# Forming the PEER product-key score sums with TensorE matmuls instead of GpSimd broadcast adds

### What is the reference?

```python
q = (xf @ w_q).reshape(t, PEER_HEADS, 2, PEER_HALF)          # 8 heads, 2 x 128
s = jnp.einsum("thcd,ckd->thck", q, sub_keys)                # 128 keys for each half
s1, i1 = lax.top_k(s[:, :, 0], PEER_TOPK)                    # 16
s2, i2 = lax.top_k(s[:, :, 1], PEER_TOPK)
cand = s1[..., :, None] + s2[..., None, :]
top_s, pos = lax.top_k(cand.reshape(t, 8, 256), PEER_TOPK)
gate = jax.nn.softmax(top_s, axis=-1)
...
hk = einsum("td,tkd->tk", xk, u_tab[ek]); act = gelu(hk) * gate; out = einsum("tk,tkd->td", act, v_tab[ek])
```

### What does the change do?

The GpSimd add and its three buffers go. In its place TensorE forms each sum in PSUM, 128 columns (one first sub-key, all second sub-keys) at a time, by two matmuls into the same columns: the second-half query with the second sub-keys, then the first-half query with one first sub-key repeated 128 times. That repeated operand, `K1rep`, is written by VectorE once for each slice. A slice and head needs 8 such pairs, in two banks; two pairs of banks alternate. ScalarE and VectorE read the sums from PSUM, in two instructions of 512 columns each instead of one of 1,024. `P.I` records an instruction with what it reads (R) and writes (W), from which the waits follow.

```diff
--- before.py
+++ after.py
@@ -1016,7 +1016,7 @@
     zs = P.psb([128, 8], F32)
     NQ = 16
     RQ = 128 // NQ
-    At = [P.psb([128, RQ, 128], F32) for _ in range(3)]
+    K1rep = [P.psb([128, RQ, 128], BF16) for _ in range(2)]
     Et = [P.psb([128, RQ, 128], F32) for _ in range(3)]
     GhB = [P.psb([128, RQ, 128], BF16) for _ in range(3)]
     git = 0
@@ -1058,25 +1058,35 @@
             P.I("dve", "tensor_tensor", out=c0[:npart, h:h + 1], in0=c0[:npart, h:h + 1], in1=zs[:npart, h:h + 1], op=ALU.subtract,
                  R=[("c0", h), ("zs", h)], W=[("c0", h)])
         for qi in range(NQ):
+            kr = K1rep[qi % 2]
+            P.I("dve", "tensor_copy", out=kr[:], in_=kTs[:, 0, qi * RQ:(qi + 1) * RQ, None].to_broadcast([128, RQ, 128]), R=["kTs"], W=[("K1rep", qi % 2)])
             for h in range(8):
                 sl = git % 3
-                A = At[sl]
                 E = Et[sl]
                 gsl = git % 3
+                ab = git % 2
                 git += 1
                 G_ = GhB[gsl]
-                s1 = s_sb[:npart, 2 * h, qi * RQ:(qi + 1) * RQ]
-                s2 = s_sb[:npart, 2 * h + 1, :]
-                P.I("pool", "tensor_tensor", out=A[:npart], in0=s1[:, :, None].to_broadcast([npart, RQ, 128]),
-                    in1=s2[:, None, :].to_broadcast([npart, RQ, 128]), op=ALU.add, R=[("s_sb", h // 2)], W=[("At", sl)])
-                P.I("act", "activation", out=E[:npart], in_=A[:npart], func=AF.Exp, bias=c0[:npart, h:h + 1], scale=1.0,
-                    R=[("At", sl), ("c0", h)], W=[("Et", sl)])
-                P.I("dve", "scalar_tensor_tensor", out=G_[:npart], in0=A[:npart], scalar=thr[:npart, h:h + 1], in1=E[:npart], op0=ALU.is_ge, op1=ALU.mult,
-                    R=[("At", sl), ("Et", sl), ("thr", h)], W=[("GhB", gsl)])
+                banks = [SBK[0], SBK[1]] if ab == 0 else [OB[0], OB[1]]
+                bnames = [("SC", 0), ("SC", 1)] if ab == 0 else [("SC", 2), ("SC", 3)]
+                for a_ in range(RQ):
+                    bk = banks[a_ // 4]
+                    col = (a_ % 4) * 128
+                    P.I("pe", "matmul", bk[:npart, col:col + 128], lhsT=qTp[:, 2 * h + 1, tb * 128:tb * 128 + npart], rhs=kTs[:, 1, :], start=True, stop=False,
+                        R=["qTp", "kTs"], W=[bnames[a_ // 4]])
+                    P.I("pe", "matmul", bk[:npart, col:col + 128], lhsT=qTp[:, 2 * h, tb * 128:tb * 128 + npart], rhs=kr[:, a_, :], start=False, stop=True,
+                        R=["qTp", ("K1rep", qi % 2)], W=[bnames[a_ // 4]])
+                Ef = E[:npart].rearrange("p a b -> p (a b)")
                 gflat = G_[:npart].rearrange("p a b -> p (a b)")
                 for half in range(2):
+                    P.I("act", "activation", out=Ef[:, half * 512:(half + 1) * 512], in_=banks[half][:npart, :], func=AF.Exp, bias=c0[:npart, h:h + 1], scale=1.0,
+                        R=[bnames[half], ("c0", h)], W=[("Et", sl, half)])
+                    P.I("dve", "scalar_tensor_tensor", out=gflat[:, half * 512:(half + 1) * 512], in0=banks[half][:npart, :], scalar=thr[:npart, h:h + 1],
+                        in1=Ef[:, half * 512:(half + 1) * 512], op0=ALU.is_ge, op1=ALU.mult,
+                        R=[bnames[half], ("Et", sl, half), ("thr", h)], W=[("GhB", gsl, half)])
+                for half in range(2):
                     P.I("pe", "matmul", PJ[half][:npart, :], lhsT=identb[:npart, :npart], rhs=gflat[:, half * 512:(half + 1) * 512], start=(h == 0), stop=(h == 7),
-                        R=[("GhB", gsl), "identb"], W=[("PJ", half)])
+                        R=[("GhB", gsl, half), "identb"], W=[("PJ", half)])
             gb = Gq[gq % 2]
             for half in range(2):
                 P.I("act", "copy", out=gb[:npart, half * 512:(half + 1) * 512], in_=PJ[half][:npart, :], R=[("PJ", half)], W=[("Gq", gq % 2)])
```

### Where does the old version spend its time?

How to read it: one execution, slowest core, us unless ns; L and a number is a source line. 1 busy time by engine, 2 the same in 40 slices (tenths; PEclk the granted TensorE clock), 3 DMA queues, 4 the chain that set the end, 5 groups by cost and what they waited for, 6 DMA issues and landing times. The chain is left out here.

```text
span 11809.0 us, 126429 instructions; the slowest of 8 cores (11695.3 to 11809.0 us)
## 1 busy us (share of the span) xinstructions
PE 6757.2 (57%) x36433; PEld 3419.7 (29%) x36979; DVE 5338.0 (45%) x7219; ACT 3080.9 (26%) x5286; POOL 3395.1 (29%) x1536
## 2 busy tenths in 40 slices
PE   4775666666745886523223222322367777777776
PEld 2332343333433333100000000000044444444444
DVE  2001101001033242477777777777745555555555
ACT  2222222222222211234334333433411111111112
POOL 0000000000000000479779777977900000000000
PEclk9777888888855997655555555555589999999998
DMA  4212122222045364000000000000032222322222
GB/s 99 46 33 44 41 43 42 40 42 53 21 75 85 63 147 83 18 10 12 10 10 12 10 10 10 12 9 9 2 65 55 54 55 54 55 52 52 55 54 64
DMA packets 360750, 503.41 MB, mean 43 GB/s; under 512 B 19208, under 2 KB 210336, under 8 KB 356352
## 3 DMA queue, kind: packets, MB, share of 16 engines
q0 software_dynamic: 213632, 298.22, 15.8%
q1 hardware_dynamic: 146448, 197.08, 5.5%
HBM read 691.82 MB, written 101.58 MB: 67 GB/s over the span
## 5 line engine op out<-in xcount | busy, mean ns | idle before, releaser
L232 PE MATMUL t<-t 128*128 128x512 bf16 (+8 forms) x36433 | 6757.2, 335 | 5005.9 <-DVE t L232 2912.1
L232 PEld LDWEIGHTS t<-t 128*128 128x128 bf16 (+2 forms) x36979 | 3419.7, 107 | 8342.9 <-issue 6729.2
L232 DVE SCALAR_TENSOR_TENSOR t<-t 128x1024 bf16<-128x1024 f32 (+8 forms) x1828 | 2734.2, 1508 | 2325.8 <-PE t L232 1456.3
L232 ACT ACTIVATE t<-t 128x1024 f32<-128x1024 f32 (+10 forms) x2920 | 2003.7, 705 | 5072.1 <-PE t L232 2552.6
L232 POOL TENSOR_TENSOR t<-t 128x1024 f32<-128x1024 f32 (+1 forms) x1152 | 3102.3, 2725 | 702.5 <-DVE t L232 578.6
L232 DVE TENSOR_TENSOR t<-t 128x256 bf16<-128x256 f32 (+7 forms) x3514 | 2042.6, 623 | 1696.8 <-ACT t L232 1063.4
L232 DVE COPY t<-t 128x512 bf16<-128x512 bf16 (+5 forms) x803 | 284.5, 354 | 1967.4 <-PE t L232 1415.5
L232 ACT COPY t<-t 128x512 bf16<-128x512 bf16 (+5 forms) x1486 | 697.2, 471 | 1648.1 <-PE t L232 1590.6
L232 POOL DMA_DIRECT2D t<-w_in x52 | 59.6, 1147 | 3422.5 <-PE t L232 3255.1
L232 ACT CAST t<-t 128x512 bf16<-128x512 f32 (+2 forms) x760 | 439.3, 578 | 1659.4 <-PE t L232 1631.8
L232 POOL DMA_DIRECT2D t<-pv x128 | 90.1, 704 | 2473.0 <-PE t L232 2140.8
(11 more groups left out here) (11 smaller groups left out, 64.6 us busy)
## 6 DMA issues: line engine op xcount, KB each, us to landing
t<-w_in POOLq DMA_DIRECT2D x52, 2048.0 KB, 16.9
t<-pu POOLq DMA_DIRECT2D x128, 512.0 KB, 6.9
t<-pv POOLq DMA_DIRECT2D x128, 512.0 KB, 5.2
t<-ck POOLq DMA_DIRECT2D x36, 1024.0 KB, 8.8
Gd<-t SPq DMA_DIRECT2D x128, 256.0 KB, 2.0
t<-Gd SPq DMA_DIRECT2D x64, 512.0 KB, 4.1
t<-OG SPq DMA_DIRECT2D x32, 774.0 KB, 5.2
OG<-t SPq DMA_DIRECT2D x64, 258.0 KB, 2.0
```

What stands on the lines that cost most here:

```text
L232: ins = getattr(eng, meth)(*args, **kw)
```

### How long did it take before?

| | us |
|---|---|
| time, median of 2 runs (lowest, highest) | 11827.53 (11723.86, 11931.2) |
| profiled execution | 11810.51 |
| its span on the slowest core | 11809.0 |
| TensorE matmuls busy | 6757.2 (57%) |
| VectorE busy | 5338.0 (45%) |
| GpSimd busy | 3395.1 (29%) |
| ScalarE busy | 3080.9 (26%) |

### Did it help?

New time over old: 1.125, so slower.

| | before | after |
|---|---|---|
| time, median (lowest to highest) | 11938.41 us (11721.86 to 12079.38, 10 runs) | 13307.71 us (13149.78 to 13408.24, 11 runs) |
| ratio after / before | | 1.125 (95% interval 1.1153 to 1.1347) |
| profiled execution | 11810.51 | 13244.29 |
| TensorE matmuls busy | 6757.2 | 8454.8 |
| VectorE busy | 5338.0 | 4693.4 |

The account below looks back on a forecast made before the run. A chain through the engines bounds the gate stage: 3456 + 100 + 490 = about 4050 us at full clock, about 5200 at half. Mostly higher clock, rounds near 3.2 us, stage some 450 us longer: 12280 us, range 12020 to 13050.

Parts of the forecast that it names:

- the new order makes a chain: Gate stage: TensorE's program order makes the next round's score sums wait for this round's accumulation; slower by over 2%, chance 0.72.
- The sum of the chain: One gate round, score sums through exponentials, mask, hops and accumulation: about 3.0 us at full clock, 4.0 at half.
- the clock would be mostly at the higher level: Gate stage: clock mostly at the higher level, so a round near 3.2 us and the stage some 450 us longer.
- 3686 + 100 + 490: Gate stage terms: rounds (3456 in the full-clock sum), 100 us for key copies, 490 us for top-k work.
- The forecast's own sum for the half clock: Whole gate stage with TensorE at the half clock throughout: about 5200 us, against about 4050 at full clock.
- busy half to two thirds of the time: TensorE's expected busy share in the new gate loop, from which mostly the higher clock level was expected.
- The key copy: Writing the replicated first sub-keys in the gate stage: perhaps 0.7 us in each of 144 slices.
- the work between blocks: Top-k work between token blocks in the gate stage: about 52 us a block, as before the change.
- The rival: Gate stage: full clock, shorter hops, cheap key copy give 2.75 us rounds, 3700 us stage, 11800 us; within 2%, chance 0.21.
- shorter hops: Rival's gate round: handovers between engines shorter than the 0.15 us to TensorE, 0.3 us a round, in the main sum.

### Why was the prediction wrong, though its direction was right?

The main cause of the slowdown is the order of TensorE's instructions. The accumulation of a round waits for that round's gates, and the score matmuls of the next round are queued behind it; score sums, exponential, mask and accumulation of a round therefore follow one another with nothing beside them. A round took 3.44 us at the upper clock level and 4.20 us at the lower, against 2.84 us with GpSimd's add, and the gate phase grew by 1418 us of a total growth of 1434. With the same work and only the score matmuls issued one round ahead (and the casts and the store of a slice a round later), the kernel took 10954 us, 0.934 of the time before, where the changed kernel took 1.125, and the gate phase 2892 us where it had taken 5082. The second cause is the clock: in this ring TensorE ran mostly at the 1.2 GHz level (0.59 of full speed on average, between 0.50 and 1.00). Useless matmuls put into the gaps of each round took the clock to 0.95 and the phase to 4403 us, so the clock was worth about 680 us and the ring at the upper level the other 740.

- **That the new order makes a chain, so that removing the bottleneck engine's work makes the kernel slower.** Right. The freed GpSimd (3395 us busy to 291) and the relieved VectorE did not shorten the loop. TensorE waited for VectorE before its accumulations 832 us of 2500, on a core with complete records, while the operands of the next round's score matmuls, but for those at the start of a slice, lay ready behind them in the queue. The Trainium skill, "TensorE: Matmul & The Clock Gate", section "Step-by-step: what each phase is for", says that matmuls stay in program order and only weight loads are pulled ahead. This case agrees: no score matmul went past a waiting accumulation in the timelines read.
- **The sum of the chain, about 3.0 us at the full clock and 4.0 at half.** Too short by 0.44 and 0.20 us. The exponential was taken at 597 ns from a group of another phase, and took 686; the mask was taken at 683 and took 749; and at the full clock the chain counted one mask after two exponentials, where the first mask starts only 0.85 us after the first exponential does and the second stands behind it, 1.41 us for the two. With these the steps are 1.03 + 0.85 + 1.41 + 0.15. The Trainium skill, "ScalarE: Activation LUTs", section "What ACT_TABLE_LOAD costs", says that an operand given as a column of 128 values adds about 93 ns to an ACTIVATE. The trace agrees: the difference here, 686 less 597, is 89 ns, and these exponentials have such a bias, which the group at 597 ns has not.
- **That the clock would be mostly at the higher level, for a mean round of 3.2 us and a phase 450 us longer.** This is the step that failed. The mean clock in the phase was 0.59, the mean round 4.04 us and the phase 1418 us longer, 970 us more than forecast. With four useless matmuls of 512 columns in the gap of every round the clock went to 0.95, the round to 3.44 us, the phase from 5082 to 4403 us and the kernel to 12478 us, 1.063 of the time before: that is what the change would have cost at the upper level, and near the 12280 us that was forecast. So about 680 of the 970 us are the clock, and about 290 the sum. The round at the upper level, 3.44 us against 3.2, accounts for 280 of these. A slip beside it did no harm, by luck: by the prediction's own terms a round of 3.2 us gives 3686 + 100 + 490 = 4276 us for the phase, 550 us longer and not 450, but the slice ends and the work between blocks came out about 70 us cheaper than priced. The forecast's own sum for the half clock, 5200 us for the phase, was close to the truth: 5167 us, counted from TensorE's first matmul in it. So the step that sank the range, 12020 to 13050 us, was reading "busy half to two thirds of the time" as enough, from two rows, one at 31% and one at 76%. On a core with complete records TensorE was busy 49% of a stretch at the upper level (9.71 of 20 us) and 66% of one at the lower (13.17 of 20), since the same matmuls take longer there, and the clock went back and forth between the two.
- **The key copy and the work between blocks.** The copy takes 683 ns, as guessed at 0.7, but a part of it lies beside other work: with four useless matmuls a round, the round behind the copy took 3.83 us instead of 3.44, so the copy cost 0.4 us a slice. The 52 us a block taken over from the kernel before held: in that same kernel the phase took 4483 us from its first matmul, and 1,152 rounds of 3.44 us and 144 slice ends of 0.4 us leave 52 us for each of nine blocks, 48 of them one wait of TensorE for the top-k work.
- **The rival, no change at 11800 us, by full clock and shorter hops.** The key copy was cheap, but the hops were not shorter, and even at 0.95 a round took 3.44 us, not 2.75, and the kernel was 6.3% slower than before.

That the sixteen small matmuls are too much work is refuted: with half of them left out, a round still took 3.63 us, and the kernel 12712 us, while all sixteen, issued one round ahead, run a round in 1.72 us at the upper level.

### What carries over to other kernels?

When work moves onto an engine that already consumes the end of the same chain, write down that engine's instruction order for two rounds: if the new producer stands behind the old consumer, double buffers don't help, and issuing the producer one round ahead is what makes the saved work count (here 1.125 of the time before without it, 0.934 with it). Cost such a ring as a sum of latencies, with durations from groups that have the same operands, and sum it at both clock levels; a TensorE that waits for others in every round should be priced at the lower level too, unless a row of a similar pattern shows otherwise. The range must then reach to the lower-level sum.

### What did the runs show of the hardware?

- Work added to an idle TensorE made the kernel faster: the gate phase took 5082 us without, 4440 with two matmuls of 512 columns a round, 4403 with four, at granted clocks of 0.59, 0.93 and 0.95.
- Busy share alone did not tell the level: with half of the score matmuls left out TensorE was busy 50% of the stretch and stayed at 0.50 throughout, and the changed kernel stood at 0.50 in a stretch in which it was busy 66%; with two useless matmuls added it was busy 56% and stood at 0.93.
- One add of VectorE in the top-k work was held up by GpSimd: of the eight adds of 256 float32 columns in the block looked at, one took 1.69 us while GpSimd's last adds ran and the others 0.42 (583 ns on average over seven blocks); without GpSimd's adds the average was 425. In the loop the relief brought no time, as VectorE did not set the pace; between blocks TensorE's longest wait for VectorE fell from 51 to 48 us.
